# Own-token products of a three-branch mixer: packed f32 replaced by split f32r with tokens by row, merges spread over the mixer

## What was changed

The own chunks become 256 columns wide and are split like the others, and each own product is three f32r products per block of the contraction, with the 80 tokens on the rows of the result. The high and low parts of `h` are those that the other products use. The branch gates, the merges, w_out and the norms after it stay in token-by-row layout, where a norm's sum comes with ACT's square. The bias of the branch gates is added by two more matmuls. The merges of the first two branches become filler work. The mLSTM state steps move from the end of the mixer and the norms into the FFN's loop, and their stores behind it. FFN and down chunks stay packed f32. The split of chunk n+1 is now issued just ahead of the unit of chunk n everywhere; before, after a many-token chunk, it was that of chunk n+2. Its first half waits only for the first half of the chunk that used the slot.

```diff
-SPLIT_AT = [at for lo, hi in ((C_XBC, C_DT), (C_GK, C_GR), (C_MK, C_MI)) for at in range(lo, hi, CW)]
...
-        if what[0] == "small" or what[0] == "w_in" and what[1] in SPLIT_AT:
+        if what[0] not in ("ada", "ffn", "down"):
...
+        def emptied(self, act, half):
+            if half == 0 and self.old in c.half_read:
+                act.wait_ge(*c.half_read[self.old])
+            else:
+                act.wait_ge(c.full, c.last_unit[self.old])
         def act(self, act):
             c.landed(act, self.n)
             if self.no >= c.SPLIT:
-                act.wait_ge(c.full, c.last_unit[c.split_chunks[self.no - c.SPLIT]])
-            for _, w in self.halves:
+                self.old = c.split_chunks[self.no - c.SPLIT]
+            for i, w in self.halves:
+                if self.no >= c.SPLIT:
+                    self.emptied(act, i)
                 act.activation(c.hi[:, self.no % c.SPLIT, w], c.whole(self.n)[:, w], ACT.Copy).then_inc(c.hi_done, 1)
         def dve(self, dve):
...
+    class Slot:
+        def __init__(self):
             self.slot = len(staged) % 2
             self.old = staged[-2] if len(staged) > 1 else None
             staged.append(self)
             self.rows = stage[:, self.slot, :]
-            self.packed = (packed or Kept)(c, ns, lhs, waits)
-            self.packed.turned = self
-            add(self.packed)
+        def room(self, eng):
+            if self.old is not None:
+                self.old.read(eng)
+        def read(self, eng):
+            raise NotImplementedError
...
+            self.product = rows_unit(n, h_parts_of, "act", lambda act, acc: act.activation(self.rows, acc, ACT.Copy), H, (self.room,))
             settle()
-            pending.append(lambda: self.turn(blocks_n, engine, take, engine_waits))
-        def room(self, eng):
-            if self.old is not None:
-                self.old.filled(eng)
-        def turn(self, blocks_n, engine, take, engine_waits):
+            pending.append(lambda: self.turn(engine, take, engine_waits))
...
+    def rows_unit(n, lhs, engine, take, waits=(), engine_waits=(), bias=None, cls=None):
+        unit = (cls or Weighted)(c, n, None, engine, None, waits, engine_waits)
+        unit.gradual, no = True, c.split_no[n]
+        c.half_chunks += 1
+        c.half_read[n] = (S("w_half_read"), c.half_chunks)
+        acc = unit.bank[0:OWN, 0:CW]
+        def products(pe):
+            for i in range(2 if bias is not None else 0):
+                pe.matmul(acc, sel[:, bias:bias + 1].to_broadcast([P, OWN]), bias_parts[:, i, :], start=(i == 0), stop=False)
+            for k in range(KT):
+                if k == KT // 2:
+                    pe.wait_ge(c.lo_done, 2 * no + 2)
+                pe.matmul(acc, lhs(0, k), c.part(c.hi, n, k, slice(0, CW)), start=(k == 0 and bias is None), stop=False)
+                pe.matmul(acc, lhs(0, k), c.part(c.lo, n, k, slice(0, CW)), start=False, stop=False)
+                last = pe.matmul(acc, lhs(1, k), c.part(c.hi, n, k, slice(0, CW)), start=False, stop=(k == KT - 1))
+                if k == KT // 2 - 1:
+                    last.then_inc(S("w_half_read"), 1)
+            return last
+        unit.products = products
+        unit.take = lambda eng: take(eng, acc)
+        add(unit)
+        return unit
...
+    class Gate(Slot):
+        def __init__(self, i, q):
+            super().__init__()
+            self.merge = None
+            self.unit = branch_gate(i, q, self.rows, (self.room,))
+            settle()
+        def read(self, eng):
+            self.merge.taken(eng)
+    def branch_gate(i, q, rows, engine_waits):
+        return rows_unit(stream("w_in", C_BR + i * D + q * CW), h_parts_of, "act",
+                         lambda act, acc: act.activation(rows, acc, ACT.Tanh, scale=0.5), BIAS, engine_waits, i * KT // 2 + q)
+    merge_us = []
+    def merge(i, q, g, gate_taken):
+        dst = merged[:, q * CW:(q + 1) * CW]
+        def take(dve, acc):
+            if i == 0:
+                return dve.scalar_tensor_tensor(dst, g, 1.0, acc, ALU.add, ALU.mult)
+            dve.scalar_tensor_tensor(g, g, 1.0, acc, ALU.add, ALU.mult)
+            dve.drain()
+            return dve.tensor_tensor(dst, dst, g, ALU.add)
+        made = rows_unit(stream(("w_br_ssd", "w_br_gla", "w_br_ml")[i], q * CW), y_parts_of, "dve", take, (on(c, "y_split", i + 1),),
+                         (gate_taken,))
+        merge_us.append(made)
+        return made
+    def gated_merge(i, q):
+        def both():
+            gate = Gate(i, q)
+            gate.merge = merge(i, q, gate.rows, gate.unit.taken)
+            return gate.merge
+        return both
+    def last_gate(q):
+        return lambda: branch_gate(2, q, br_last[:, q * CW:(q + 1) * CW], [lambda eng: [u.filled(eng) for u in ML_US[-1]]])
+    def y_split(flat, ready):
+        before = merge_us[-4:]
+        i = len(merge_us) // 4
+        src = blocks(flat)
+        def act(act):
+            ready(act)
+            for u in before:
+                u.filled(act)
+            act.activation(y_parts[:, :, 0, :], src, ACT.Copy).then_inc(S("y_hi"), 1)
+        def dve(dve):
+            dve.wait_ge(S("y_hi"), i + 1)
+            dve.tensor_tensor(y_parts[:, :, 1, :], src, y_parts[:, :, 0, :].bitcast(F32), ALU.subtract).then_inc(S("y_split"), 1)
+        add(Do(act=act, dve=dve))
...
+    later_fillers = [[("m%d" % i, gated_merge(i, q)) for q in range(4)] for i in range(2)] + [[("g2", last_gate(q)) for q in range(4)]]
...
+    y_split(z_flat, on(c, "ya"))
+    for items in (later_fillers[0], [("split", lambda: y_split(yb_flat, on(c, "yb")))], later_fillers[1], later_fillers[2]):
+        fillers.extend(items)
...
     while fillers:
-        fill(2)
-        steps(3)
...
+        fill(1)
     settle()
...
+    y_split(mq_flat, on(c, "yc"))
...
+    for q in range(4):
+        merge(2, q, br_last[:, q * CW:(q + 1) * CW], keep["g2"][q].taken)
+        if q == 1:
+            g_mix_us = gain_rows(0, g_mix)
+        if q == 2:
+            g_ffn_us = gain_rows(1, g_ffn)
...
+    class Out(Weighted):
+        readers = 2
+        def act(self, act):
+            self.filled(act)
+            act.activation(sq_rows[:, self.at], self.acc, ACT.Square, accum_out=ssq[:, self.q:self.q + 1]).then_inc(self.free, 1)
+        def dve(self, dve):
+            dve.wait_ge(self.free, self.before + 1)
+            dve.tensor_tensor(x1[:, self.at], self.acc, g_mix[:, self.at], ALU.mult).then_inc(self.free, 1)
+    out_us = []
+    for q in range(4):
+        u = rows_unit(stream("w_out", q * CW), y_parts_of, None, None, [h.taken for h in halved], (), None, Out)
+        u.q, u.at, u.acc = q, slice(q * CW, (q + 1) * CW), u.bank[0:OWN, 0:CW]
+        out_us.append(u)
+    def row_root(name, n, before):
+        def dve(dve):
+            before(dve)
+            dve.tensor_reduce(r_row[:], ssq[:, 0:n], AX, ALU.add)
+            dve.drain()
+            dve.tensor_scalar(r_row[:], r_row[:], 1.0 / D, EPS, ALU.mult, ALU.add)
+            dve.drain().then_inc(S(name + "_var"), 1)
+        def pool(pool):
+            pool.wait_ge(S(name + "_var"), 1)
+            root(pool, r_row[:]).then_inc(S(name + "_root"), 1)
+        add(Do(dve=dve, pool=pool))
+    halves = [slice(half * PW, (half + 1) * PW) for half in range(2)]
+    def residual(name, t):
+        def dve(dve):
+            for u in g_mix_us + g_ffn_us:
+                u.taken(dve)
+            dve.wait_ge(S("res_in"), 16)
+            dve.wait_ge(S(name + "_root"), 1)
+            for at in halves:
+                dve.scalar_tensor_tensor(x1[:, at], t[:, at], r_row[:], (res if t is x1 else x1)[:, at], ALU.mult, ALU.add).then_inc(S(name), 1)
+        add(Do(dve=dve))
+    def x1_ready(dve):
+        for u in out_us + g_mix_us:
+            u.taken(dve)
+    row_root("x1", 4, x1_ready)
+    residual("x1", x1)
...
+    def x1_squares(act):
+        for half, at in enumerate(halves):
+            act.wait_ge(S("x1"), half + 1)
+            act.activation(sq_rows[:, at], x1[:, at], ACT.Square, accum_out=ssq[:, half:half + 1]).then_inc(S("x1_sq"), 1)
+    add(Do(act=x1_squares))
+    row_root("h2", 2, on(c, "x1_sq", 2))
+    n2 = merged
+    def n2_act(act):
+        act.wait_ge(S("h2_root"), 1)
+        for at in halves:
+            act.activation(n2[:, at], x1[:, at], ACT.Copy, scale=r_row[:]).then_inc(S("n2"), 1)
+    add(Do(act=n2_act))
+    h2 = blocks(gvo_all)
+    h2_us = []
+    for half in range(2):
+        ks = slice(4 * half, 4 * half + 4)
+        def turns(pe, bank, half=half):
+            for b in range(4):
+                k = 4 * half + b
+                last = pe.transpose(bank[:, b * OWN:(b + 1) * OWN], n2[:, k * P:(k + 1) * P], ident[0:OWN, 0:OWN])
+            return last
+        def take(dve, bank, ks=ks):
+            dve.tensor_tensor(h2[:, ks, :], blocks(bank[:], 4), scale2[:, ks, :], ALU.mult)
+            dve.drain()
```

(192 more changed lines are left out.)

93 lines of the change are left out of this document (53 added, 40 removed).

## What the kernel has to compute

```python
h = rmsnorm(x, g_pre_mix) * (1 + sc1) + sh1
z, xbc, dt, gq, gk, gv, gr, glr, mq, mk, mv, mi, mf, mo, br = split(h @ w_in)
y_a = group_rmsnorm(ssd(conv(xbc), dt) * silu(z))
y_b = group_rmsnorm(gla(gq, gk, gv, gate(glr))) * silu(gr)
y_c = group_rmsnorm(sigmoid(mo + b_o) * mlstm(mq, mk, mv, mi, mf))
g = sigmoid(br + b_branch)                       # three gates of 1024 channels
merged = g0 * (y_a @ w_br_ssd) + g1 * (y_b @ w_br_gla) + g2 * (y_c @ w_br_ml)
x = x + g1c * rmsnorm(merged @ w_out, g_post_mix)
h = rmsnorm(x, g_pre_ffn) * (1 + sc2) + sh2
x = x + g2c * rmsnorm((silu(h @ w_gate) * (h @ w_up)) @ w_down, g_post_ffn)
```

## The kernel as it stood

| what | value |
|---|---|
| time, median of three | 777.29 us |
| the profiled execution | 781.22 us, span of its slowest core (7) 779.7 us |
| core 0 of that execution | span 764.4 us, granted clock 0.904 |
| PE / PEld busy, slowest core | 682.9 us (88%) / 602.9 us (77%) |
| DVE / ACT busy | 267.2 us (34%) / 148.6 us (19%) |
| chain that ended last | PE 76%, DMA 9%, DVE 5%, issue 3%, ACT 3% |
| read from HBM | 137.30 MB |

### One profiled run, no edit

The page is one execution under the profiler, slowest core; times in us unless marked ns, Lnnn a source line. Parts: engine busy times, 40 slices in busy tenths (PEclk is TensorE's granted clock), DMA queues, the critical chain, the costliest instruction groups (busy, mean ns, idle before and its releaser), DMA issues.

```text
span 779.7 us, 17805 instructions; the slowest of 8 cores (760.9 to 779.7 us)
## 1 busy us (share of the span) xinstructions
PE 682.9 (88%) x7052; PEld 602.9 (77%) x7052; DVE 267.2 (34%) x631; ACT 148.6 (19%) x309; POOL 42.6 (5%) x60
## 2 busy tenths in 40 slices
PE   0659859989999799999999999999899889988795
PEld 0348647878979777889998898999788778877695
DVE  2253654455563344334033424131322232111001
ACT  2041443222050112222121022011010011111000
POOL 0310020000150200000001000000000000000000
PEclk9859659988999989999889899988888777889887
DMA  8972324543593324335221717153669753999791
GB/s 251 338 265 96 110 76 140 164 162 138 189 309 125 129 88 164 129 148 213 108 109 32 256 55 271 55 182 145 217 204 301 254 216 112 311 315 308 256 335 60
DMA packets 22261, 143.01 MB, mean 183 GB/s; under 512 B 3989, under 2 KB 4373, under 8 KB 5542
## 3 DMA queue, kind: packets, MB, share of 16 engines
q1 hardware_dynamic: 22182, 141.88, 53.7%
HBM read 137.30 MB, written 4.57 MB: 182 GB/s over the span
## 4 chain that ended last, share of the span: by engine, by line
PE 76%; DMA 9%; DVE 5%; issue 3%; ACT 3%; DVEq 1%; POOL 0%; ACTq 0%; SPq 0%; POOLq 0%
PE bank L363 16%; PE bank L629 10%; PE bank L630 10%; PE bank L631 10%; DMA w_raw<-in_weights 9%; PE bank L360 9%; PE bank L543 6%; PE bank L710 3%; PE bank L2086 1%; PE bank L596 1%; PE bank L2052 1%; DVE w_lo L533 1%; DVE mid L969 1%; PE bank L2099 1%; DVE mid L966 1%
## 5 line engine op out<-in xcount | busy, mean ns | idle before, releaser
L629 PE MATMUL bank<-w_hi,acts 128*128 128x256 f32 x448 | 135.3, 302 | 1.7 <-DVE w_lo L533 1.7
L630 PE MATMUL bank<-w_lo,acts 128*128 128x256 f32 x448 | 128.5, 287 | 0.0
L631 PE MATMUL bank<-w_hi,acts 128*128 128x256 f32 x448 | 128.5, 287 | 0.0
L629 PEld LDWEIGHTS bank<-w_hi,acts 128*128 128x128 f32 x448 | 87.5, 195 | 7.7 <-issue 7.2
L360 PE MATMUL bank<-w_raw,gvo 128*32 128x384 f32 (+1 forms) x624 | 82.2, 554 | 10.9 <-DMA w_raw<-in_weights 8.3
L363 PE MATMUL bank<-w_raw,h_own 128*32 128x128 f32 x720 | 90.0, 290 | 0.0
L360 PE MATMUL bank<-w_raw,h_own 128*32 128x384 f32 (+1 forms) x720 | 89.2, 529 | 0.0
L630 PEld LDWEIGHTS bank<-w_lo,acts 128*128 128x128 f32 x448 | 87.3, 195 | 1.8 <-issue 1.4
L631 PEld LDWEIGHTS bank<-w_hi,acts 128*128 128x128 f32 x448 | 87.3, 195 | 0.0
L363 PEld LDWEIGHTS bank<-w_raw,h_own 128*32 128x32 f32 x720 | 79.8, 113 | 4.9
L363 PE MATMUL bank<-w_raw,gvo 128*32 128x128 f32 (+1 forms) x624 | 82.6, 300 | 0.0
(11 more groups left out here) (384 smaller groups left out, 1066.0 us busy)
## 6 DMA issues: line engine op xcount, KB each, us to landing
w_raw<-in_weights SPq DMA_DIRECT2D x122, 1024.0 KB, 7.0
front<-in_x SPq DMA_DIRECT2D x2, 1024.0 KB, 9.6
states<-in_s_ssd SPq DMA_DIRECT2D x1, 1024.0 KB, 10.0
gla_s<-in_s_gla SPq DMA_DIRECT2D x1, 1024.0 KB, 12.9
ml_s<-in_s_mlc SPq DMA_DIRECT2D x1, 1024.0 KB, 14.8
out_ssd<-states SPq DMA_DIRECT2D x1, 1024.0 KB, 10.1
states<-in_s_mlc SPq DMA_DIRECT2D x1, 1024.0 KB, 8.3
out_gla<-gla_s SPq DMA_DIRECT2D x1, 1024.0 KB
```

The costliest lines, as they stand in the source:

```text
L629: pe.matmul(out, lhs(0, k), rhs(0, k), start=(k == 0), stop=False)
L630: pe.matmul(out, lhs(0, k), rhs(1, k), start=False, stop=False)
L631: last = pe.matmul(out, lhs(1, k), rhs(0, k), start=False, stop=(k == steps - 1))
```

## On the chip

New time over old: 1.0373, so slower.

| | before | after |
|---|---|---|
| median | 777.87 us (4 runs) | 806.08 us (4 runs) |
| ratio, 95% interval | | 1.0373 (1.0327 to 1.0418) |
| spans of the eight cores, profiled execution | 760.9 to 779.7 us | 796.4 to 805.0 us |

A forecast was written before the change was run, and what follows sets the result against it. It took TensorE as the bound over most of the length (busy 88%), the FFN partly bound by the weight stream. Terms: 11 + 3 - 4 - 8 - 3 - 8 - 6 + 4 = -11, so about 766 us; range 746 to 787 us.

The forecast's parts named there:

- the allowance for waits: Filler work, now dependent on splits by ACT and DVE, waits where those engines lag: 4 us more.
- The rival: Splits stand in order behind the mixers' long DVE work: 0.6 us on each of 46 chunks, 790 us; slower 0.20.
- DVE's load in the runs of own chunks: With 46 more chunks split, at 2.46 us of DVE each, DVE is nearly as loaded as TensorE there.
- the serial stretches: Last output transpose to the FFN, 16 us: row sums from ACT, no ones-matmuls, diagonals or broadcasts; 8 us less.
- The last norm: Norm at the end, built like the stretch before the FFN: 3 us less.
- mLSTM steps moved for free, 8 us: State steps leave the critical stretch for an FFN that waits for weights at times: 8 us less.
- the pace of the new product: Own products: one 256-column f32r matmul every 0.119 us, 2.85 us per 24; about 11 us more over 23 products.
- the early merges: First two merges become filler where DMA idles over half the time; fewer waits at merges and for weights: 6 us less.
- the layout: Transposes of gate, merge and output products go, at 0.5 us each; after those the new layout needs, about 4 us gained.
- the forecast's terms other than the waits: Own products 11 and bias matmuls 3 us more; layout 4, serial stretch 8, last norm 3, mLSTM 8, merges 6 less.

## Looking back

### Why the prediction was wrong

The forecast was 766 us, 1.5% faster; it is 806.08 us, 3.7% slower (ratio 1.0373, 1.0327 to 1.0418). The main cause: 46 chunks of own-token weights, which TensorE used to read raw, must now be split by ACT and DVE first, and these two engines execute in order, behind the mixers' convolutions and decays. TensorE lost its independent filler work. With those splits left out and every matmul, load, merge and norm kept, calm cores (those of the upper group of granted clocks in an execution) took 741 us, against 798 us after and 767 us before.

- **The step that failed: the allowance for waits.** The sum held 4 us for filler work that waits where ACT and DVE lag. Own products alone waited 56 to 57 us for a low part, 47 to 49 us of it before 320 us, where the kernel before waited 15.8 us for splits in all. The reasoning went by the engines' share of busy time and by the pace within runs of own chunks. But the 16 us gap arises while DVE is busy only 12 of 20 us: the split needs 4.4 us of ACT and DVE and comes 18 us after the product of the chunk before began, for it stands last in a chain. The Trainium skill, PSUM — Partial Sum Buffer, section Engine vs sequencer instructions, says that the queues of ScalarE, VectorE and GpSimd are strict FIFO. The trace agrees: on core 0 ACT stood idle 4.03 us for DVE at 90.5 us while a landed chunk waited to be split (the last load before its split at 97.23 had landed by 82 us).
- **The rival had the mechanism and nearly the price.** It named splits in order behind the mixers' DVE work, 28 us from 0.6 us on each chunk, and 790 us, above the forecast's range at its top of 787. The waits are not spread: 7 of them make 48.5 us before 320 us. It was given too little weight (0.20 for all that is slower by over 1%), though the kernel before already showed how late a split can come. There a many-token product waited 10.3 us for a low part behind the second mixer's decay arithmetic, which follows the same convolution (core 0):

```profile
110.94 0.55 PE L629 MATMUL bank<-acts,w_hi 128*128 128x256 f32 x1 [10.32 <-DVE w_lo L533]
```

- **The order of the splits was misread and had no term.** The description said that before, after a many-token chunk, the split was of the chunk after next. In truth both programs split only the next chunk that needs it; the change shortens how far away it may lie, from two chunks to one, so it can no longer be issued across a condition-vector chunk. With the limit at two again and all else as after, the calm cores took 781 us, and those of the kernel after 798 us on the same chip, and waits of 12.2, 3.1 and 0.4 us around 240 us had become one of 7.3. In the kernel before, a limit of one chunk cost nothing to be seen (calm cores 760 to 773 us). So some 17 of the 30 us between calm cores of before and after are owed to the order, on top of the need to split; the two parts don't add up apart.
- **DVE's load in the runs of own chunks** was named without a size. The splits of the 28 gate, merge and output chunks cost 13 us: with only the 18 chunks of z, gq, gr, mq and mo unsplit the calm cores took 754 us, with all 46 unsplit 741 us. Between 540 and 660 us DVE is busy 83 us on core 0, before 34 us. With 44 of the 46 own splits cut to an eighth of their columns in the same place, two calm cores took 772 us: some 26 us are split work. The 31 us from there to 741 hold the place in the order with its waits, but also the two splits of full size, so the parting is rough.
- **Right: the serial stretches.** The norms from w_out to the FFN were to save 8 us; on core 0, from the start of the last w_out matmuls to the FFN, they save 6.8 (17.7 to 10.9). The last norm was to save 3; from the start of the last down product's matmuls to the end it is 8.3 us, and before 11.1 us: 2.7 saved.
- **Partly off: mLSTM steps moved for free, 8 us.** From its first matmul to the start of its last the FFN with the down product grew on core 0 from 115.2 us (638.16 to 753.35) to 122.4 us (672.02 to 794.46). The work moved, and little of it was hidden: TensorE was busy 114.8 us of it against 101.7, while its waits for weights fell from 10.3 to 4.5 us. The granted clock was 0.88 there against 0.91, which makes some 4 of the 7 us by an estimate (115.2 x 0.91 / 0.88 = 119.1).
- **Right: the pace of the new product.** 2.85 us for its 24 matmuls rested on one matmul every 0.119 us; the new own product of core 0 keeps it at full clock (9 starts from 82.67 to 83.62 us). At the lower clock, as behind the wait of 16.1 us, there is one every 0.213 us (100.25 to 101.96 us). What the early merges and the layout saved (6 and 4 us in the sum) was not measured apart.
- **Right in sign: the rest of the change gains.** Without the splits it is 26 us faster than before (741 against 767); the forecast's terms other than the waits summed to 15. How much of the rest is clock was not isolated: calm cores were granted about 0.93 without the splits, 0.90 with them, 0.91 before.

### What to carry to other kernels

Filler work fills gaps only if it needs nothing from the engines that make the gaps: before you add a preparing step on another engine, find for each piece where that step would stand in the other engine's order, and what the instruction ahead of it waits for. Busy shares don't show this; ACT was busy 30% of the span, and a split in its order still left TensorE waiting for 16 us. Move the preparing step across unrelated work, as far as free buffers allow, before judging the product by its matmuls.

### What was not expected of the hardware

- A wait also slows the work behind it. After TensorE had stood idle 16.1 us, core 0 was granted 0.50 of full clock up to 100 us and 0.69 in the next 5 us, where matmuls followed each other after 0.213 us and not 0.119. In the stretch from 220 to 240 us, with 7.8 us of matmuls, it was granted 0.73, where before, with 20 us of them, it had 1.00. These are mixes of the two levels, 1.2 and 2.4 GHz. Not every low stretch comes of a wait: from 80 to 85 us the kernel before was granted 0.52 with TensorE busy all of the 5 us, and from 80 to 100 us 0.68 with 17.3 us of matmuls, against 0.59 after with 3.9. With the splits up to two chunks ahead, 9.7 us less waiting of own products (55.8 to 46.1) went with 17 us less of calm span.
- A small operation is not cheap in proportion. With the splits cut to an eighth, by shape on DVE (core 7):

```profile
L551 DVE TENSOR_TENSOR w_lo<-w_raw,w_hi 128x1024 fp32r<-128x1024 f32 x44 | 55.8, 1307 | 36.9 <-ACT w_hi L546 36.9
L551 DVE TENSOR_TENSOR w_lo<-w_raw,w_hi 128x128 fp32r<-128x128 f32 x88 | 22.8, 300 | 36.3 <-ACT w_hi L546 36.0 <-issue 0.4
```

An eighth of the columns took 300 of 1307 ns, nearly a quarter.
